# Mixer of a decoder layer: the up projection of 752 tokens as seven block products instead of eight

## The chip, the cores and the metric

One core of a Trainium2 chip runs the whole kernel. The time is the device time of one execution in microseconds; the number compared is the median of several runs.

## What is computed

One step of a decoder layer for 1024 prompt tokens and 64 sampled tokens (8 sequences of 8), width 1024. The change touches only the last part, the channel mixer, which reads the normalised activations `h2`:

```python
up = jnp.einsum('btd,df->btf', h2, lp['w_up'])             # 1024 -> 6144 = gate | value
up_c, new_ffn_buf = causal_dwconv(up, ffn_buf, lp['ffn_conv_w'], lp['ffn_conv_b'])   # width 3
act = jax.nn.gelu(up_c[..., :D_FF]) * up_c[..., D_FF:]     # D_FF = 3072
x = x + jnp.einsum('btf,fd->btd', act, lp['w_down'])       # then a final RMSNorm
```

All values are fp32. The kernel splits each operand of a large product into a high part (rounded to the matmul's type) and a low part (the rest), and adds three matmuls: high by high, high by low, low by high.

## The kernel before

`mixer` keeps the residual stream `x2` and the split activations `h2_hi`, `h2_lo` (128 partitions x 8 blocks of the width x 1088 tokens) in SBUF. It walks over 24 pairs: pair j is 128 gate columns (p = 0) and the 128 value columns that belong to them (p = 1). Three pairs (`GF = 3`) make a turn, eight turns the mixer.

TensorE (L2419 to L2444): for each pair and p three units, one for each chunk of tokens (384, 384, 320); a unit is 8 blocks x 3 matmuls into one of six PSUM banks (L2432). After the second unit of a turn stands the down projection of the turn before (`down`, L2380): nine tiles of 128 tokens, two halves each of 512 columns, nine matmuls a half (L2412), banks 6 and 7 in alternation. A transpose (L2377) turns the last convolution inputs, which are outputs too.

ScalarE splits the high parts of the weights (L2455, L2494), multiplies each unit out of PSUM by the convolution's last tap with its bias (L2511), computes gelu (L2473) and the activation's high part (L2479). VectorE forms the low parts of the weights (L2576, L2615), adds the other two taps unit by unit (L2637 to L2657), multiplies gate and value (L2670), forms the activation's low part (L2590) and adds the down projection to `x2` (L2566). SP loads weights one block ahead, three buffers in turn, and stores the states. GpSimd does nothing in the mixer. The order of each engine's in-order queue is the list `turn`; SP, TensorE, ScalarE and VectorE run it as a hardware loop for turns 1 to 6. The first two units of the first pair are computed in the stage before (L1840). In the last turn the adds are followed by the final norm, tile by tile (L2532 to L2552).

## Time and profile before

| | us |
|---|---|
| median of 3 runs | 1938.87 (1938.35 to 1943.27) |
| span of the profiled execution | 1936.0 |
| TensorE busy | 1887.3 (97%) |
| VectorE busy | 1278.9 (66%) |
| ScalarE busy | 868.7 (45%) |
| mixer, from TensorE's first matmul of L2432 to the end | 1080.2 to 1936.0 |

Each row of the section below is a line of the profiler's page or of an answer from the trace. Busy time on TensorE counts overlapping matmuls, so the distance of their starts has to be taken from the chain. The chain is followed back from the last instruction: at each step to what released it or to the instruction ahead on its engine.

### The profile page before, as it was taken

How to read it: one execution, taken by the hardware profiler on the slowest of the kernel's cores; microseconds unless marked ns; L12 is line 12 of the kernel's file. 1: busy time of each engine (PE TensorE's matmuls, PEld its weight loads, DVE VectorE, ACT ScalarE, POOL GpSimd, SP SyncE). 2: the span in 40 equal slices, each digit the busy share in tenths (PEclk: the TensorE clock that was granted, in tenths of full speed). 3: DMA queues.
4: the chain of work that ended last, by engine and by line, in shares of the span. 5: the costliest groups of instructions: out<-in, count | busy, mean ns of one | idle time of the engine just before them, and what ended most of it. 6: DMA issues, size and time to landing. Idle time of an engine off the chain costs nothing. (4 is left out here: it accounts for less than half of the span.)

```text
span 1936.0 us, 37599 instructions
## 1 busy us (share of the span) xinstructions
PE 1887.3 (97%) x13112; PEld 1712.6 (88%) x13112; DVE 1278.9 (66%) x2835; ACT 868.7 (45%) x1686; POOL 43.7 (2%) x78
## 2 busy tenths in 40 slices
PE   6999999999999999979999999999999999999998
PEld 6999999999999999956665999989898999999896
DVE  6776767676767676875544774748475665748476
ACT  6766657575757474743343431313031322314033
POOL 0000000000000000031100000000000000000000
PEclk9999999999999999989999999999999999999999
DMA  6421211111212122399994220202021111102012
GB/s 200 154 63 50 66 50 59 54 54 52 63 46 64 45 60 72 134 343 370 377 347 164 66 65 24 77 11 77 11 66 33 55 44 45 55 23 76 11 46 105
DMA packets 166409, 182.86 MB, mean 94 GB/s; under 512 B 9542, under 2 KB 138534, under 8 KB 166294
## 3 DMA queue, kind: packets, MB, share of 16 engines
q1 hardware_dynamic: 165081, 180.66, 28.3%
q8 instruction: 55, 0.90, 0.2%
q10 hardware_dynamic: 1212, 0.81, 0.1%
q14 instruction: 61, 0.49, 0.1%
HBM read 162.49 MB, written 24.20 MB: 96 GB/s over the span
## 5 line engine op out<-in xcount | busy, mean ns | idle before, releaser
L1298 PE MATMUL ps<-h_hi,w_hi 128*128 128x384 f32 (+1 forms) x1152 | 386.6, 336 | 5.0 <-DVEq L1013 3.4
L1298 PE MATMUL ps<-h_hi,w_lo 128*128 128x384 f32 (+1 forms) x1152 | 376.5, 327 | 0.0
L1298 PE MATMUL ps<-h_lo,w_hi 128*128 128x384 f32 (+1 forms) x1152 | 376.4, 327 | 0.0
L2432 PE MATMUL ps<-h_hi,f_w_hi 128*128 128x320 f32 (+1 forms) x1136 | 370.7, 326 | 0.8 <-PEq L1587 0.8
L2432 PE MATMUL ps<-h_hi,f_w_lo 128*128 128x320 f32 (+1 forms) x1136 | 370.4, 326 | 0.0
L2432 PE MATMUL ps<-h_lo,f_w_hi 128*128 128x320 f32 (+1 forms) x1136 | 370.2, 326 | 0.0
L2511 ACT ACTIVATE yc<-ps,f_prm 128x384 f32<-128x384 f32 x144 | 93.3, 653 | 556.6 <-PE ps L2432 382.8
L2412 PE MATMUL ps<-d_hi,act 128*128 128x512 f32 x816 | 257.1, 390 | 0.5 <-issue 0.5
L1298 PEld LDWEIGHTS ps<-h_hi,w_hi 128*128 128x128 f32 x1152 | 217.2, 189 | 9.0 <-issue 4.0
L1298 PEld LDWEIGHTS ps<-h_lo,w_hi 128*128 128x128 f32 x1152 | 217.1, 188 | 0.6
L1298 PEld LDWEIGHTS ps<-h_hi,w_lo 128*128 128x128 f32 x1152 | 216.8, 188 | 0.0
L2432 PEld LDWEIGHTS ps<-h_hi,f_w_hi 128*128 128x128 f32 x1136 | 213.2, 188 | 1.5 <-issue 1.1
L2432 PEld LDWEIGHTS ps<-h_lo,f_w_hi 128*128 128x128 f32 x1136 | 213.2, 188 | 0.3
L2432 PEld LDWEIGHTS ps<-h_hi,f_w_lo 128*128 128x128 f32 x1136 | 213.2, 188 | 0.0
L2566 DVE TENSOR_TENSOR x<-x,ps 128x512 f32<-128x512 f32 x144 | 97.9, 687 | 139.1 <-PE ps L2412 136.6
L2412 PEld LDWEIGHTS ps<-d_hi,act 128*128 128x128 f32 x816 | 153.2, 188 | 32.8 <-issue 0.7
L2412 PE MATMUL ps<-d_lo,act 128*128 128x512 f32 x432 | 168.2, 389 | 0.0
L2637 DVE SCALAR_TENSOR_TENSOR yc<-ps,f_prm,yc 128x383 f32<-128x383 f32 x144 | 82.2, 571 | 82.6 <-ACT yc L2511 80.4
L965 ACT ACTIVATE E<-E,nmx 128x256 f32<-128x256 f32 (+7 forms) x128 | 98.1, 769 | 14.7 <-DVE nmx L1241 10.1
L1237 DVE CUSTOM_DVE_ANT_0 E<-ps,bias 128x256 f32<-128x256 f32 (+7 forms) x128 | 91.4, 752 | 18.9 <-PE ps L1386 18.2
L2412 PEld LDWEIGHTS ps<-d_lo,act 128*128 128x128 f32 x432 | 81.1, 188 | 16.7
L838 ACT ACT_TABLE_LOAD x72 | 92.4, 1283 | 3.2
(320 smaller groups left out, 2894.0 us busy)
## 6 DMA issues: line engine op xcount, KB each, us to landing
k<-in_cache_k SPq DMA_DIRECT2D x64, 512.0 KB, 6.5
vr<-in_cache_v SPq DMA_DIRECT2D x60, 512.0 KB, 6.4
w_raw<-in_w_in SPq DMA_DIRECT2D x48, 512.0 KB, 3.9
f_raw<-in_w_up SPq DMA_DIRECT2D x48, 512.0 KB, 3.9
f_raw<-in_w_down SPq DMA_DIRECT2D x24, 512.0 KB, 3.7
bias<-bias_tiles_dram SPq DMA_DIRECT2D x8, 576.0 KB, 3.8
merged_dram<-mg SPq DMA_DIRECT2D x8, 544.0 KB, 2.7
wo_raw<-in_w_out SPq DMA_DIRECT2D x8, 512.0 KB, 5.8
```

The lines of the kernel that those rows point to most:

```text
L838: act.preload_act_table_set(TABLE_AT[s[0]][TURN.index(s)])
L965: act.activation(E[i][:, 0:n], E[i][:, 0:n], ACT.Exp, bias=nmx[:, i:i + 1], accum_out=den[:, i:i + 1]).then_inc(exp_done, 1)
L1237: dve.tensor_tensor_reduce(out=halves(E[i], j), in0=scores(i, j, first), in1=halves(bias, j, c0), scale=1.0, scalar=-3e38, op0=ALU.add, op ...
L1298: last_ = pe.matmul(bank(s)[:, 0:n], w[:, W_SLOT[g], k, :], x[:, k, off:off + n], start=(k == 0 and i == 0), stop=(k == KT - 1 and i == 2))
L2412: l_ = pe.matmul(ps[:, down_bank(e), :], a, w[:, j, 512 * hf:512 * (hf + 1)], start=(j == 0 and i == 0), stop=(j == GF - 1 and i == len(pa ...
L2432: l_ = pe.matmul(ps[:, e % 6, 0:n], w[:, p, k, :], x[:, k, off:off + n], start=(k == 0 and i == 0), stop=(k == KT - 1 and i == 2))
L2511: act.activation(yc[:, e % 3, 0:n], ps[:, e % 6, 0:n], ACT.Identity, bias=prm[:, p, FCONV_W:FCONV_W + 1], scale=prm[:, p, FCONV_W - 1:FCON ...
L2566: dve.tensor_tensor(x2, x2, ps[:, down_bank(e), :], ALU.add).then_inc(add_done, 1)
L2637: link(dve.scalar_tensor_tensor(out=y[:, 1:np_], in0=x[:, 0:np_ - 1], scalar=w[1], in1=y[:, 1:np_], op0=ALU.mult, op1=ALU.add))
```

## The change

A turn is now two pairs (`GF = 2`, twelve turns, pairs k = 2f and 2f + 1). Pairs 0 and 1 are computed as before. For the others (k = 2 to 23) the tokens are cut in 752 = 2 x 376 and the remaining 336. The 336 are computed as before (`chunk_2`, groups c2g and c2v, 24 matmuls each). For the 752, the pair's weights are a 2 x 2 matrix of blocks: A11, A12 the gate columns with the first and second half of the width, A21, A22 the value columns. The tokens are the other matrix: B11, B12 the first half of the width for tokens 0 to 375 and 376 to 751, B21, B22 the second half. The product takes seven block products instead of eight (Winograd's form), each of 4 blocks x 3 matmuls of 376 columns:

P1 = A11 B11, P2 = A12 B21, P3 = S4 B22, P4 = A22 Tc, P5 = S1 Ta, P6 = S2 Tb, P7 = S3 (B22 - B12)

with four sums of weights per pair, S3 = A11 - A21, S1 = A21 + A22, S2 = A22 - S3, S4 = A12 - S2, made by VectorE in place of the loaded blocks, split by ScalarE (high) and VectorE (low) like the blocks; and three sums of tokens made and split once, while pairs 0 and 1 are computed (`token_step`, `token_low`, `high_tokens`; B22 - B12 takes the place of B12). ScalarE copies P1 out of PSUM into a row buffer; seven additions on VectorE (`combine`: u2, c11, u3, c21, c22, u4, c12) build the four quarters of the two output rows from there.

The convolution now runs over a whole row of 1104 columns in SBUF (prompt and, for each sequence, two state columns and eight tokens), two VectorE instructions for each p; GpSimd copies the states in and out of the row. The chunk's columns are copied from PSUM into the row by ScalarE.

The down projection of turn f - 1 stands behind the fifth product (P1, P2, P4, P6, P7) of the turn's first pair; its half tiles are six matmuls into three banks in turn, in the last turn six banks. In the last pair c2g and c2v come behind the products. The high parts of S2 and S3 lie in the slots of A21 (which only c2v reads). ScalarE, VectorE, GpSimd and SP are unrolled; TensorE keeps a loop over turns 2 to 10. A weight block is loaded when P3 of the pair two before has ended, two down rows when the down projection before has.

The diff, cut to the queues' orders and to what they call:

```diff
-GF = 3
+GF = 2
 NG = DFF // 128 // GF
-NUP = 6 * GF
-STATES_AT_UNIT = ("U", 0, 0, 2)
+NJ = GF * NG
+HK = KT // 2
+CH = 376
+C2 = 2 * CH
+NY = SEQ + DEC_B * (2 + DEC_T)
+LEAD = 640
+BLOCKS = {"A11": (0, 0), "A12": (0, HK), "A21": (1, 0), "A22": (1, HK)}
+SUMS = {"S3": ("A11", "A21", "A11", "subtract"), "S1": ("A21", "A22", "A21", "add"),
+        "S2": ("A22", "S3", "A22", "subtract"), "S4": ("A12", "S2", "A12", "subtract")}
+HOME = {"S3": "A11", "S1": "A21", "S2": "A22", "S4": "A12"}
+PLAIN_GROUPS = ("g0", "g1", "v0", "v1", "c2g", "c2v")
+GROUPS = ("c2g", "c2v", "P1", "P2", "P4", "P6", "P7", "P5", "P3")
+LAST_GROUPS = ("P1", "P2", "P4", "P6", "P7", "P5", "P3", "c2g", "c2v")
+BANK_OF = {"g0": 0, "g1": 1, "v0": 2, "v1": 3, "c2g": 5, "c2v": 6,
+           "P1": 0, "P2": 1, "P4": 2, "P6": 3, "P7": 4, "P5": 0, "P3": 1}
+ADDS = {"u2": ("11", "P6", "add", "12"), "c11": ("11", "P2", "add", "11"), "u3": ("12", "P7", "add", "22"),
+        "c21": ("22", "P4", "subtract", "21"), "c22": ("22", "P5", "add", "22"), "u4": ("12", "P5", "add", "12"),
+        "c12": ("12", "P3", "add", "12")}
...
+            def load_raw(k):
+                if k >= NJ:
+                    return
+                if k == GF + 1:
+                    sp.wait_ge(block_lo, at_lo(1, 1, "A22"))
+                elif k > GF:
+                    sp.wait_ge(pe_done, at_pe(k - 2, "P3"))
+                for p in range(2):
+                    sp.dma_start(raw[k % 2][p], w_up[:, :, 128 * k + DFF * p:128 * (k + 1) + DFF * p])\
+                      .then_inc(raw_in[k % 2][p], 16)
+            def load_down(f):
+                for j in range(GF):
+                    sp.dma_start(d_raw[:, j, :], w_dn[:, GF * f + j, :]).then_inc(d_in[j], 16)
...
+            load_raw(1)
+            load_prm(0)
+            load_prm(1)
+            load_raw(2)
+            sp.wait_ge(tlo_done, 4)
+            load_down(0)
+            load_prm(2)
+            for f in range(1, NG):
+                load_raw(2 * f + 1)
+                store_states(f - 1)
+                load_prm(2 * f + 1)
+                sp.wait_ge(dn_done, 2 * NT * f)
+                load_down(f)
+                load_raw(2 * f + 2)
+                load_prm(2 * f + 2)
...
+            def states(k):
+                pool.wait_ge(prm_in[k % GF], 16 * (k // GF + 1))
+                for p in range(2):
+                    if k:
+                        pool.wait_ge(cv_done[p], nth(k - 1))
+                    pool.tensor_copy(samples(p)[:, :, 0:2],
+                                     prm[k % GF][:, p, FCONV_W + 1:FROW].rearrange("p (b t) -> p b t", b=DEC_B))\
+                        .then_inc(state_in[p], 1)
+            def new_states(k):
+                if k % GF == 0 and k:
+                    pool.wait_ge(st_t, k // GF)
+                for p in range(2):
+                    pool.wait_ge(c2_copied[p], nth(k))
+                    pool.tensor_copy(stc[:, GF * (k % GF) + p, 0:2], row[p][:, SEQ:SEQ + 2])
+                    pool.tensor_copy(stc[:, GF * (k % GF) + p, 2:NST].rearrange("p (b t) -> p b t", b=DEC_B),
+                                     samples(p)[:, :, DEC_T:DEC_T + 2]).then_inc(stc_done[p], 1)
...
+            def product(f, j, name):
+                k = 2 * f + j
+                last = isinstance(k, int) and k == NJ - 1
+                first = isinstance(k, int) and k == GF
+                plain = {"P1": "A11", "P2": "A12", "P4": "A22"}
+                total = {"P6": "S2", "P7": "S3", "P5": "S1", "P3": "S4"}
+                x_hi, x_lo = {"P1": (token(c.h2_hi, "B11"), token(c.h2_lo, "B11")),
+                              "P2": (token(c.h2_hi, "B21"), token(c.h2_lo, "B21")),
+                              "P3": (token(c.h2_hi, "B22"), token(c.h2_lo, "B22")),
+                              "P7": (token(c.h2_hi, "B12"), token(c.h2_lo, "B12")),
+                              "P5": (t_hi[:, 0, :, :], t_lo[:, 0, :, :]), "P6": (t_hi[:, 1, :, :], t_lo[:, 1, :, :]),
+                              "P4": (t_hi[:, 2, :, :], t_lo[:, 2, :, :])}[name]
+                if name in plain:
+                    hi, lo = weight(w_hi, plain[name]), weight(w_lo, plain[name])
+                    pe.wait_ge(block_lo, at_lo(k, j, plain[name]))
+                else:
+                    hi, lo = sum_hi(total[name], last), sum_lo(j, total[name])
+                    pe.wait_ge(sum_lo_done, at_sum_lo(k, j, total[name]))
+                if first and name in ("P4", "P7"):
+                    pe.wait_ge(tlo_done, 3 if name == "P4" else 4)
+                if name == "P5":
+                    pe.wait_ge(s11_copied, nth_sum(k))
+                elif name == "P3":
+                    pe.wait_ge(added, at_add(k, j, "c11"))
+                elif first:
+                    if BANK_OF[name] < 4:
+                        pe.wait_ge(plain_copied, 4 + BANK_OF[name] + 1)
+                else:
+                    for done in {"P1": ("c22", "u4"), "P2": ("c12",), "P4": ("c21",), "P6": ("u2",), "P7": ("u3",)}[name]:
+                        pe.wait_ge(added, at_add(k - 1, 1 - j, done))
+                split_product(BANK_OF[name], CH, hi, lo, x_hi, x_lo, range(HK)).then_inc(pe_done, 1)
...
+                chunk_2(f, 0, 0)
+                chunk_2(f, 0, 1)
+                product(f, 0, "P1")
+                product(f, 0, "P2")
+                product(f, 0, "P4")
+                product(f, 0, "P6")
+                turn_states(f - 1, 7)
+                product(f, 0, "P7")
+                down(f - 1)
+                product(f, 0, "P5")
+                product(f, 0, "P3")
+                last = isinstance(f, int) and f == NG - 1
+                if not last:
+                    chunk_2(f, 1, 0)
+                    chunk_2(f, 1, 1)
+                product(f, 1, "P1")
+                product(f, 1, "P2")
+                product(f, 1, "P4")
+                product(f, 1, "P6")
+                product(f, 1, "P7")
+                product(f, 1, "P5")
+                product(f, 1, "P3")
+                if last:
+                    chunk_2(f, 1, 0)
+                    chunk_2(f, 1, 1)
...
+            def high_sum(k, name):
+                if k < GF or k >= NJ:
+                    return
+                last = k == NJ - 1
+                act.wait_ge(sum_done, at_sum(k, name))
+                if last and name in ("S2", "S3"):
+                    act.wait_ge(pe_done, at_pe(k - 1, "P3"))
+                elif name in ("S2", "S3"):
+                    act.wait_ge(pe_done, at_pe(k, "c2v"))
+                elif k > GF:
+                    act.wait_ge(pe_done, at_pe(k - 1, "P5" if name == "S1" else "P3"))
+                act.activation(sum_hi(name, last), raw_block(k, name), ACT.Copy).then_inc(sum_hi_done, 1)
...
+            def turn(f):
+                k = 2 * f
+                if f > 1:
+                    high_block(k - 1, "A21")
+                    high_sum(k - 1, "S1")
+                    high_sum(k - 1, "S4")
+                    taps(k - 2, 0)
+                    taps(k - 2, 1)
+                    gelu(k - 2)
+                    high_sum(k - 1, "S2")
+                    high_sum(k - 1, "S3")
+                high_block(k, "A11")
+                if f > 1:
+                    copy_chunk_2(k - 1, 0)
+                    high_part(k - 2)
+                high_block(k, "A12")
+                if f > 1:
+                    first_copy(k - 1)
+                    copy_chunk_2(k - 1, 1)
+                high_block(k, "A22")
+                high_block(k, "A21")
+                if f > 1:
+                    taps(k - 1, 0)
+                high_down(f - 1)
+                taps(k - 1, 1)
+                gelu(k - 1)
+                high_sum(k, "S2")
+                copy_chunk_2(k, 1)
+                high_sum(k, "S3")
+                first_copy(k)
+                high_part(k - 1)
+                high_block(k + 1, "A12")
+                high_sum(k, "S1")
+                copy_chunk_2(k, 0)
+                high_block(k + 1, "A11")
+                high_sum(k, "S4")
+                high_block(k + 1, "A22")
+                state_rows(f - 1, 7)
+            def last_pair():
+                k = NJ - 1
+                high_block(k, "A21")
+                high_sum(k, "S1")
+                high_sum(k, "S4")
+                high_sum(k, "S3")
+                high_sum(k, "S2")
+                taps(k - 1, 0)
+                taps(k - 1, 1)
+                gelu(k - 1)
+                first_copy(k)
+                high_part(k - 1)
+                high_down(NG - 1)
+                taps(k, 1, 0, C2)
+                taps(k, 0, 0, C2)
+                gelu(k, 0, C2)
+                copy_chunk_2(k, 0)
+                taps(k, 0, C2, NY)
+                high_part(k, 0, LEAD)
...
+            def combine(k, name):
+                x, prod, op, y = ADDS[name]
+                dve.wait_ge(pe_done, at_pe(k, prod))
+                if name in ("u2", "c11"):
+                    dve.wait_ge(s11_copied, nth_sum(k))
+                else:
+                    dve.wait_ge(added, at_add(k, k % GF, {"u3": "u2", "c21": "u3", "c22": "u3", "u4": "u2", "c12": "u4"}[name]))
+                at = [row[int(z[0]) - 1][:, 2 + CH * (int(z[1]) - 1):2 + CH * int(z[1])] for z in (y, x)]
+                dve.tensor_tensor(at[0], at[1], ps[:, BANK_OF[prod], 0:CH], ALU.add if op == "add" else ALU.subtract)\
+                   .then_inc(added, 1)
+            def conv(k, p, t0=0, t1=NY, i=0):
+                w = [prm[k % GF][:, p, n:n + 1] for n in range(FCONV_W)]
+                y = y_of(p, k % GF)[:, t0:t1]
+                dve.wait_ge(y_done[p], nth(k) + i)
+                dve.scalar_tensor_tensor(out=y, in0=row[p][:, 1 + t0:1 + t1], scalar=w[1], in1=y, op0=ALU.mult,
+                                         op1=ALU.add).then_inc(tap_done[p], 1)
+                dve.wait_ge(tap_done[p], nth(k) + i)
+                dve.scalar_tensor_tensor(out=y, in0=row[p][:, t0:t1], scalar=w[0], in1=y, op0=ALU.mult, op1=ALU.add)\
+                   .then_inc(cv_done[p], 1)
...
+            def plain_body():
+                for i in range(5):
+                    token_step(i)
+                token_low(0)
+                token_step(5)
+                token_step(6)
+                low_block(1, "A11")
+                low_block(1, "A12")
+                conv(0, 0)
+                low_block(1, "A21")
+                low_block(1, "A22")
+                conv(0, 1)
+                token_low(1)
+                multiply(0)
+                token_step(7)
+                token_step(8)
+                token_low(2)
+                low_part(0)
+                token_low(3)
+                conv(1, 0)
+            def turn(f):
+                k = 2 * f
+                if f == 1:
+                    low_block(k, "A11")
+                    low_block(k, "A12")
+                    weight_sum(k, "S3")
+                    low_block(k, "A22")
+                    low_block(k, "A21")
+                    weight_sum(k, "S1")
+                    weight_sum(k, "S2")
+                    weight_sum(k, "S4")
+                conv(k - 1, 1)
+                low_sum(k, "S2")
+                multiply(k - 1)
+                low_sum(k, "S3")
+                low_down(f - 1)
+                low_part(k - 1)
+                combine(k, "u2")
+                combine(k, "c11")
+                low_block(k + 1, "A11")
+                add(f - 1, 0)
+                low_sum(k, "S4")
+                add(f - 1, 1)
+                add(f - 1, 2)
+                weight_sum(k + 1, "S3")
+                add(f - 1, 3)
+                combine(k, "u3")
+                low_block(k + 1, "A22")
+                add(f - 1, 4)
+                add(f - 1, 5)
+                add(f - 1, 6)
+                low_sum(k, "S1")
+                add(f - 1, 7)
+                add(f - 1, 8)
+                add(f - 1, 9)
+                add(f - 1, 10)
+                low_block(k + 1, "A21")
+                add(f - 1, 11)
+                weight_sum(k + 1, "S1")
+                add(f - 1, 12)
+                low_block(k + 1, "A12")
+                add(f - 1, 13)
+                add(f - 1, 14)
+                add(f - 1, 15)
+                add(f - 1, 16)
+                weight_sum(k + 1, "S2")
+                add(f - 1, 17)
+                combine(k, "c21")
+                weight_sum(k + 1, "S4")
+                combine(k, "c22")
+                combine(k, "u4")
+                combine(k, "c12")
+                low_sum(k + 1, "S1")
+                conv(k, 0)
+                conv(k, 1)
+                low_sum(k + 1, "S3")
+                multiply(k)
+                low_sum(k + 1, "S4")
+                low_sum(k + 1, "S2")
+                if f == NG - 1:
+                    low_part(k)
+                    low_down(f)
+                low_block(k + 2, "A11")
+                if f < NG - 1:
+                    low_part(k)
+                low_block(k + 2, "A12")
+                combine(k + 1, "u2")
+                weight_sum(k + 2, "S3")
+                combine(k + 1, "c11")
+                combine(k + 1, "u3")
+                low_block(k + 2, "A21")
+                low_block(k + 2, "A22")
+                combine(k + 1, "u4")
+                weight_sum(k + 2, "S1")
+                if f == NG - 1:
+                    combine(k + 1, "c21")
+                    combine(k + 1, "c22")
+                    combine(k + 1, "c12")
+                    return
+                combine(k + 1, "c12")
+                weight_sum(k + 2, "S2")
+                combine(k + 1, "c21")
+                weight_sum(k + 2, "S4")
+                combine(k + 1, "c22")
+                conv(k + 1, 0)
```


## Rows read from the trace of the kernel before

**Rows 1.** the header of the page: busy time and share of each engine
```profile
PE 1887.3 (97%) x13112; PEld 1712.6 (88%) x13112; DVE 1278.9 (66%) x2835; ACT 868.7 (45%) x1686; POOL 43.7 (2%) x78
```

**Rows 2.** the chain that ended last: start us, us, engine, line, count
```profile
1151.56 35.40 PE ps L2412 x156
1186.96 3.52 PE ps L2432 x24
1190.48 0.11 PE ps L2377
1190.59 67.65 PE ps L2432 x408
...
1889.97 0.49 issue
```

**Rows 3.** a turn's window: us, busy us (count) by engine, granted clock
```profile
1190.00:1297.00 107.00, 107.00 (x594) 100.84 (x592) 68.36 (x162) 27.69 (x46) 0.00 (x0) 1.00 0.15 46
```

**Rows 4.** VectorE in order of time: start us, us, instruction, [idle before]
```profile
1231.12 1.22 DVE L2576 TENSOR_TENSOR f_w_lo<-f_raw,f_w_hi 128x1024 fp32r<-128x1024 f32 x1
1232.26 0.17 DVE L2633 COPY f_prm<-fprm 128x20 f32 x1
...
1233.16 0.62 DVE L2637 SCALAR_TENSOR_TENSOR yc<-ps,f_prm,yc 128x383 f32<-128x383 f32 x1 [0.74 <-ACT yc L2511]
1233.82 0.62 DVE L2639 SCALAR_TENSOR_TENSOR yc<-ps,f_prm,yc 128x382 f32<-128x382 f32 x1
...
1245.85 0.56 DVE L2670 TENSOR_TENSOR yc<-yc,gl 128x384 f32<-128x384 f32 x1 [0.23 <-DVE f_carry L2649]
1246.32 1.22 DVE L2615 TENSOR_TENSOR d_lo<-f_raw,d_hi 128x1024 fp32r<-128x1024 f32 x1
```

**Rows 5.** groups by shape in the mixer, VectorE: count, busy us, mean ns
```profile
L2566 DVE TENSOR_TENSOR x<-x,ps 128x512 f32<-128x512 f32 x144 | 97.9, 687 | 139.1 <-PE ps L2412 136.6 <-DMA gl<-in_norm_final 1.4 <-DVE f_carry L2649 0.9
L2576 DVE TENSOR_TENSOR f_w_lo<-f_raw,f_w_hi 128x1024 fp32r<-128x1024 f32 x46 | 56.2, 1223 | 15.4 <-issue 10.6 <-DVE f_stc L2663 4.1
L2552 DVE SCALAR_TENSOR_TENSOR f_raw<-x,y_st,gl 128x1024 f32<-128x1024 f32 x8 | 10.3, 1285 | 0.3
```

**Rows 6.** groups by shape in the mixer, ScalarE
```profile
L2511 ACT ACTIVATE yc<-ps,f_prm 128x384 f32<-128x384 f32 x96 | 63.7, 671 | 237.6 <-DVE f_prm L2633 154.7 <-PE ps L2432 63.7 <-issue 19.1
L2455 ACT ACTIVATE f_w_hi<-f_raw 128x1024 fp32r<-128x1024 f32 x46 | 48.3, 1050 | 0.0
L2473 ACT ACTIVATE gl<-yc 128x384 f32<-128x384 f32 x48 | 24.8, 517 | 9.8 <-DVEq L2667 9.7
```

**Rows 7.** DMA issues: KB each, median us to landing
```profile
f_raw<-in_w_up SPq DMA_DIRECT2D x48, 512.0 KB, 3.9
```

**Rows 8.** where the mixer starts, TensorE and VectorE in order of time
```profile
1080.17 0.39 PE L2432 MATMUL ps<-h_hi,f_w_hi 128*128 128x320 f32 x1 [0.81 <-PEq L1587]
1080.47 0.91 DVE L2579 MEMSET x<- 64x1024 f32 x1 [0.27 <-issue]
```

**Rows 9.** TensorE idle elsewhere: its row, and windows with the granted clock
```profile
834.38 4.88 PE L1722 MATMUL ps<-k,qd 32*32 32x256 f32 x147 [4.78 <-PEq L597]
836.00:838.00 2.00, 2.00 (x83) 0.50 0.99 356
1928.70:1934.00 5.30, 0.00 (x0) 1.00 0.35 90
```

**Rows 10.** VectorE in the last down projection, in order of time
```profile
1915.87 0.15 DVE L2548 RECIPROCAL y_st<-y_st 128x1 f32<-128x1 f32 x1
...
1918.59 0.16 DVE L2548 RECIPROCAL y_st<-y_st 128x1 f32<-128x1 f32 x1
```

**Rows 11.** GpSimd's groups and a VectorE group beside them (sampled stage)
```profile
L1605 POOL TENSOR_TENSOR wo_lo<-wo_raw,wo_hi 128x1024 fp32r<-128x1024 f32 x4 | 10.9, 2737 | 12.3 <-ACT wo_hi L1927 12.3
L1600 POOL COPY p_new<-P 128x8 f32<-128x8 f32 x7 | 1.3, 190 | 75.3 <-ACT P L1906 75.3
...
L2088 DVE TENSOR_TENSOR wo_lo<-wo_raw,wo_hi 128x1024 fp32r<-128x1024 f32 x4 | 9.0, 2286 | 0.7 <-ACT wo_hi L1927 0.7
```

More of the change, by code:

```diff
@@ L2204, in mixer @@
[L2204 to L2214 removed]
+    w_hi, w_lo = c.f_w_hi, c.f_w_lo
```

732 lines of the change are left out of this document (410 added, 322 removed).

## Prediction

> **What bounds the kernel now.** I read the page's header first: TensorE is busy for 97% of the span, VectorE for 66% and ScalarE for 45% [rows 1]. As pipelined matmuls always look busy, I went on to the chain of waits over the mixer. It is TensorE from 1080 us to the end: a turn of three pairs is 67.65 + 3.52 us of up projection and 35.40 us of down projection, and six such turns follow each other without a hole [rows 2]. Only 0.49 us of waiting stands ahead of the last down projection. So what counts is the number of matmuls times the time from one start to the next (the pitch). The chain gives it by shape: 24 matmuls of 320 columns in 3.52 us (146.7 ns), 156 of 512 in 35.40 us (226.9 ns) [rows 2]. The line through the two is 0.418 ns a column and 13 ns fixed: 174 ns at 384, 170.4 at 376, 153.6 at 336. Check: 12 units of 24 at 384 and 5 at 320 give 67.7 us; the chain has 67.65. A matmul's own duration overlaps the next one's and is not what it costs. Granted clock in the steady turns: 1.00, the level of 2.4 GHz [rows 3].
>
> **The arithmetic of the change.** Per pair before: 96 matmuls at 384 and 48 at 320 are 16.70 + 7.04 = 23.74 us. Per changed pair: 7 products of 12 at 376 are 14.31 us, 48 at 336 are 7.37 us, together 21.69. Gain 2.05 us, for 22 pairs 45.0 us. The down projection has the same matmuls in smaller turns (104 of 512 columns, 23.6 us); four more transposes at 0.11 us [rows 2] add 0.4 us.
>
> **VectorE and ScalarE per turn.** A turn is now two pairs: on TensorE 2 x 21.69 + 23.6 + 0.1 = 67.1 us. VectorE's prices: a 1024-column tensor_tensor is followed by the next after 1.14 us, a 384-column one after 0.47 us [rows 4], so 512 columns 0.60 us, 1104 columns 1.23 us. A scalar_tensor_tensor is 1285 ns at 1024 [rows 5], so 1.37 us at 1104, and 0.04 us more if the next waits on it [rows 4]. Added per turn: 24 block operations (low parts of eight blocks, eight sums, their eight low parts) 14.5 us; low parts of two down rows 2.3; 18 adds at 0.61 11.0; 14 combines at 376 columns 7.0; four convolutions of two whole-row taps 10.8; multiply 2.5; low part of the activation 2.6. Sum 50.7 us, 76% of the turn (before: 68.4 us in 107 [rows 3]). ScalarE, from 1050 ns at 1024 and 517 at 384 columns [rows 6], comes to some 26 us. Neither is full, so I cost them at nothing where the order of the in-order queues lets TensorE run on.
>
> That order decides, so I followed a turn from its start T = 0 (end of P3 of the pair k-1). TensorE: two chunk units to 7.4, P1 to 9.4, P2, P4 and P6 to 15.6, P7 to 17.85, down projection to 41.5, P5 and P3 to 45.6, chunk units of k+1 to 52.9, its P1, P2, P4 to 59.1, P6, P7, P5, P3 to 67.1. **First narrow place: the down projection at 17.85 wants the low activation of k-1.** VectorE does c12, two sums, c21 and c22 to 2.9, the four taps to 8.3, low_sum S2, multiply, low_sum S3, low_down and low_part to 14.4. Slack 3.4 us. Behind low_down's wait stand low_part and the combines of k; behind copy_chunk_2 on ScalarE, which waits for the last tap, stands high_sum S3, free from 8.7 and wanted through its low part at 15.8 (P7). **Second: P6 of k+1 at 59.1 wants the low part of S2.** high_sum S2 and S3 may start only when c2v has ended (52.9), as their high parts lie in the A21 slots that it reads; behind them in order come low S3, multiply, low S4, low S2: 0.15 + 1.15 + 0.60 + 1.22 + 0.60 + 0.69 = 4.4 us of the 6.15 us that P1, P2 and P4 give. Slack 1.7 us. Elsewhere in the turn: each of 18 half tiles (1.36 us) has three banks, and VectorE's 17 us of adds and interposed block work fit in the 23.6; the loads of pair k+1, on SP behind the parameter load, go out at T = 0 and land after 3.9 us alone [rows 7], two of them before 8, wanted at 12; those of k+2 go out behind the two down rows at 45.6 and are wanted at 55. The state stores move behind load_raw and ahead of the next down rows, with 25 us to spare. So ten steady turns cost no stall: 0.
>
> **The ends.** At the start nine token steps and low parts of 1504 columns (1.64 to 1.75 us each on VectorE) stand ahead of low_block(1). VectorE starts 0.3 us behind TensorE and has a 0.9 us memset first [rows 8]; eight such operations and two blocks end 16.3 us behind TensorE's start, whose work of pair 0 lasts 15.4 us: stall 0.9. Pair 2's first blocks wait for ScalarE, which has the last plain copies in front: they are split 2.6 us after pair 1 ends. Start: 3.5 us, all of it fetched back if ScalarE is quicker, 7 if each wait costs 0.2 us more. In the last pair no chunk units stand between P3(22) and P1(23), so the cover of the second narrow place is gone: S2's low part comes behind four ScalarE splits, two taps rows (1.27 us each) [rows 6], conv(22,0), conv(22,1), low S3, multiply and low S4, 11.5 us behind P3(22); P1, P2, P4 cover 6.15: stall 5.3 us. The last down projection then waits 1.4 us for the first 640 activation columns (before: 0.5). Idle that long may cost the clock: TensorE once stood 4.78 us and worked at a granted 0.50, the level of 1.2 GHz, through 838 us, while after 1928.7 the clock held until 1934 [rows 9]. Bounds 0 and 2 us (half of the 4 us that it worked at that level); I take 1, as the two places disagree. At the end a tile is 2.72 us on TensorE (twelve at 226.9) instead of 4.08, and add, add, reciprocal and scaling take VectorE the same 2.72 us [rows 10]. It starts with 1.6 us of arrears and the last norm comes 5.9 us behind TensorE's last matmul instead of 3.75: +2.2.
>
> **Sum.** -45.0 + 0.4 (transposes) + 3.5 + 5.3 + 0.9 (the last wait, 1.4 for 0.5) + 1.0 + 2.2 = -31.7 us. The profiled execution of before spans 1936.0 us and the median of the runs is 1938.87, 2.9 us above. 1936.0 - 31.7 = 1904.3 in the profile, 1907 as a median.
>
> **Unknown costs.** GpSimd has no work in the mixer now; it gets six small copies a pair. Their nearest row is 190 ns [rows 11]. The same group shows that a 1024-column tensor_tensor of VectorE beside a GpSimd tensor_tensor of that size took 2286 ns, against 1223 ns without one [rows 5, 11]. Twelve copies a turn, each holding VectorE up by its own length, are 2.3 us of VectorE's 16 us of free time; the bounds of this term are 0 and 2.3 us a turn (a gain is excluded, no VectorE work is taken by them that was dense), and I take 0, as none of the twelve is bound to fall into the 4.4 us chain. The Trainium skill, page "SBUF — State Buffer", section "SBUF: two separate sides", says that VectorE with two inputs in SBUF and GpSimd exclude each other for a whole instruction. The doubling agrees with that rule. By the rule at its worst six copies of 0.2 us stand in the second chain of each turn, which makes it 5.6 us, still under the 6.15 that cover it; so the sum is the same by rule and by row. Second unknown: an extra wait between instructions. Where a VectorE instruction waited on the one before and a semaphore step lay between, the gap was 0.23 us [rows 4]; where nothing was awaited it was negative. Bounds per turn 0 and 71 instructions x 0.23 = 16.3 us, on VectorE; I take 0 for the same reason as above: most waits are long satisfied.
>
> **The rivals.** *A small stall in every turn.* If the waits of the second chain cost 0.23 us on each of its six steps, it is 5.8 us, still under 6.15; with GpSimd's copies in it, it is over by 1 to 2 us. Eleven turns: +11 to +22 us, 1918 to 1929. For it: only 1.7 us of slack; against: VectorE has free time right ahead of it. *VectorE becomes the bound, slower than before.* 50.7 + 16.3 + 2.3 = 69.3 us against TensorE's 67.1; a turn of 70.0 us cancels the 31.7 us (31.7 / 11 = 2.9 us a turn), that is, from 0.24 us behind each of its 71 instructions; at 0.3 us it is a turn of 74.3 us, 7.2 us too long, 1986 us. For it: VectorE is 76% full on paper and every instruction has one to four waits. Against: the dense stretches of now show start after start without gap. *The ends cost nothing:* the last pair's stall falls away, because TensorE has queued matmuls or ScalarE's taps are early: 1907 - 5.3 - 1.0 - 3.5 = 1897. *It doesn't do what it says:* if matmuls of 376 columns had no lower price than those of 384 before, or product groups carried 0.1 us of sequencing each, 14 groups a turn would give back 15 us: 1922; the 9-matmul groups of the down projection show no such cost [rows 2].
>
> **How the numbers follow.** Forecast as summed 0.50; small stall in every turn 0.20; ends free 0.10; group cost 0.05; VectorE bound and slower 0.10; stalls that just cancel 0.05. The predicted time is 1907. The range takes in all but the last two: 1896 to 1929. A measurement of this kernel can tell some 0.3% (6 us) from no change: faster 0.84, within 0.05, slower 0.11.
>
> **What would show it.** Right: in the profile after, TensorE's chain has steady turns of 67.1 us (11 of them in the mixer, 84 matmuls of 376 and 48 of 336 columns a pair), pitches of 170 and 154 ns; a first stall of about 1 us and one of 2.6 near 1096 and 1120 us, one of 5 us in the last pair; VectorE at 50 to 55 us a turn. Wrong: turns of 69 us and idle time ahead of P6 released by VectorE's low_sum (second chain), or ahead of the down projection (first chain); VectorE instructions with a gap behind each; tensor_tensor at 512 columns over 0.75 us with GpSimd beside it; a granted clock under 1 in the steady turns.

## The result, and the profile after

The changed kernel takes 1923.87 us (median of 4 runs, 1920.68 to 1924.98) against 1938.66 for the kernel before (1938.35 to 1943.27): ratio 0.9918, 95% interval 0.9902 to 0.9934, that is 0.7 to 1.0% faster. The forecast was 1907 with a range of 1896 to 1929. So the sign and the range held, but half of the gain is missing. The profiled execution spans 1922.3 us (before 1936.0): 13.7 us gained where the sum said 31.7.

The header of the page of the kernel after, which answers to [rows 1]:

```profile
PE 1863.5 (97%) x12852; PEld 1678.9 (87%) x12852; DVE 1356.7 (71%) x2389; ACT 934.9 (49%) x1790; POOL 104.2 (5%) x224
```

TensorE is still the engine that is always busy; VectorE has 78 us more work and is still far from full. The chain of waits of the kernel after (start us, us, engine, line, count), which answers to [rows 2]:

```profile
1123.78 0.45 DVE f_w_lo L2941
...
1124.30 0.69 DVE f_w_lo L2941
...
1125.09 17.45 PE ps L2518 x96
1142.54 0.11 PE ps L2511
1142.64 2.07 PE ps L2518 x12
1144.71 24.32 PE ps L2640 x104
1169.03 41.84 PE ps L2518 x252
1210.87 0.11 PE ps L2511
```

A turn is what lies between two transposes (L2511): 1210.87 - 1142.54 = 68.33 us, and the prediction had 67.1. It is made of TensorE alone, without a wait. The down projection shows it most plainly: 104 matmuls in 24.32 us are 233.8 ns each, where the same matmuls took 226.9 [rows 2]. What TensorE did wait for in the whole mixer of the kernel after (us in total, times, longest):

```profile
PE ps L2518 <- DVE f_slo L2962: 5.3, 1, 5.3
PE ps L2518 <- DVE f_w_lo L2941: 2.9, 2, 2.5
PE ps L2640 <- issue: 1.3, 1, 1.3
PE ps L2518 <- PEq L1587: 0.8, 1, 0.8
```

These are the stalls of the prediction, at its places and nearly at its sizes: 5.3 for 5.3, 0.4 and 2.5 for 0.9 and 2.6, 1.3 for 1.4. None is in a steady turn. One turn's window, which answers to [rows 3] (us, busy us and count of PE, PEld, DVE, ACT, POOL, then granted clock):

```profile
1210.00:1279.00 69.00, 69.00 (x375) 64.17 (x374) 51.76 (x72) 23.71 (x39) 5.14 (x12) 1.00 0.16 47
```

VectorE 51.8 us for 50.7 summed, ScalarE 23.7 for 26, and the clock is at its upper level: so neither a small stall in every turn nor a fallen clock explains the 1.24 us. Windows behind the two long stalls of the kernel after (same columns), which answer to [rows 9], show where the clock did fall, to 0.50, the level of 1.2 GHz:

```profile
1126.00:1128.00 2.00, 2.00 (x8) 2.00 (x8) 1.97 (x4) 2.00 (x3) 0.00 (x0) 0.50 0.50 130
1128.00:1130.00 2.00, 2.00 (x13) 2.00 (x13) 1.97 (x3) 1.28 (x2) 0.00 (x0) 0.92 0.03 8
...
1866.00:1868.00 2.00, 0.00 (x0) 0.00 (x0) 2.00 (x3) 1.17 (x3) 0.00 (x0) 0.50 0.00 0
1868.00:1870.00 2.00, 1.95 (x6) 1.95 (x7) 1.93 (x3) 1.93 (x3) 0.00 (x0) 0.50 0.00 0
1870.00:1872.00 2.00, 2.00 (x8) 2.00 (x8) 1.70 (x2) 0.00 (x0) 0.00 (x0) 0.50 0.00 0
1872.00:1874.00 2.00, 2.00 (x12) 2.00 (x11) 1.00 (x2) 0.00 (x0) 0.00 (x0) 0.89 0.00 0
```

After 2.5 us of idle time TensorE starts 8 matmuls in 2 us, then 13. The groups of the mixer in the kernel after (count, busy us, mean ns, idle before), which answer to [rows 5] and [rows 11]:

```profile
L2919 DVE TENSOR_TENSOR x<-x,ps 128x512 f32<-128x512 f32 x216 | 147.5, 686 | 91.1 <-PE ps L2640 84.4
L2981 DVE TENSOR_TENSOR f_row<-f_row,ps 128x376 f32<-128x376 f32 x154 | 81.5, 543 | 64.1 <-PE ps L2518 63.6
...
L2487 POOL COPY f_row<-words 128x16 f32<-128x16 f32 x24 | 18.0, 752 | 404.8 <-DVE f_ya L2992 404.8
L2497 POOL COPY f_stc<-f_row 128x2 f32<-128x2 f32 x48 | 17.0, 353 | 172.8 <-ACT f_row L2726 86.6 <-PE ps L2511 86.2
```

VectorE's prices held (686 ns for 687). GpSimd's copies, two of their four kinds here, take 309 to 752 ns, not 190, and still cost nothing: among TensorE's waits above is none on them.

### The profile page after: what moved, and what is told of

Same layout as the page of the kernel before. It is cut to its first block and busy times, and to the rows that moved or that the text cites. A ratio compares the mean times of both kernels' runs of the same rounds, so it can differ in the third digit from the quotient of the medians.

```text
span 1922.3 us, 35948 instructions
## 1 busy us (share of the span) xinstructions
PE 1863.5 (97%) x12852; PEld 1678.9 (87%) x12852; DVE 1356.7 (71%) x2389; ACT 934.9 (49%) x1790; POOL 104.2 (5%) x224
## 5 line engine op out<-in xcount | busy, mean ns | idle before, releaser
L2640 PE MATMUL ps<-d_hi,act 128*128 128x512 f32 x816 | 263.7, 397 | 1.3 <-issue 1.3
L2518 PE MATMUL ps<-h_hi,f_w_lo 128*128 128x336 f32 (+3 forms) x692 | 226.4, 327 | 0.0
L2919 DVE TENSOR_TENSOR x<-x,ps 128x512 f32<-128x512 f32 x216 | 147.5, 686 | 91.1 <-PE ps L2640 84.4
L2518 PE MATMUL ps<-h_hi,f_w_hi 128*128 128x336 f32 (+3 forms) x608 | 197.8, 325 | 3.7 <-DVE f_w_lo L2941 2.9
L2518 PE MATMUL ps<-h_lo,f_w_hi 128*128 128x336 f32 (+3 forms) x608 | 197.6, 325 | 0.0
L2702 ACT ACTIVATE f_s_hi<-f_raw_b 128x512 fp32r<-128x512 f32 x11 | 7.0, 633 | 283.1 <-PE ps L2518 283.1
L2518 PEld LDWEIGHTS ps<-h_hi,f_w_lo 128*128 128x128 f32 x692 | 130.5, 189 | 0.6
L2981 DVE TENSOR_TENSOR f_row<-f_row,ps 128x376 f32<-128x376 f32 x154 | 81.5, 543 | 64.1 <-PE ps L2518 63.6
L2518 PEld LDWEIGHTS ps<-h_hi,f_w_hi 128*128 128x128 f32 x608 | 114.7, 189 | 4.5 <-DVE f_w_lo L2941 3.4
L2518 PEld LDWEIGHTS ps<-h_lo,f_w_hi 128*128 128x128 f32 x608 | 114.8, 189 | 0.0
```

The costliest lines, as they stand in the source:

```text
L2518: l_ = pe.matmul(ps[:, bank, 0:n], w[:, k, :], x[:, k, :], start=(at == 0 and i == 0), stop=(at == len(ks) - 1 and i == 2))
L2640: l_ = pe.matmul(ps[:, down_bank(f, e), :], a, w[:, j, 512 * hf:512 * (hf + 1)], start=(j == 0 and i == 0), stop=(j == GF - 1 and i == len ...
L2702: act.activation(sum_hi(name, last), raw_block(k, name), ACT.Copy).then_inc(sum_hi_done, 1)
L2919: dve.tensor_tensor(x2, x2, ps[:, down_bank(f, e), :], ALU.add).then_inc(add_done, 1)
L2981: dve.tensor_tensor(at[0], at[1], ps[:, BANK_OF[prod], 0:CH], ALU.add if op == "add" else ALU.subtract)\
```

## The question, and four accounts of it

The turn is longer by 1.24 us of pure matmul time. The theory that I formed on seeing this (the theory of addresses below): the pitch of a matmul depends on where its operands lie in SBUF. In the kernel before every tile begins at a multiple of 256 bytes from every other and every chunk of tokens too (1536 and 3072 bytes); in the kernel after the down weights lie at 122496, the activations at 138880 with rows of 9024 bytes, and the chunks of tokens begin 1504 and 3008 bytes into a row. Rivals: the denser traffic of VectorE, ScalarE and GpSimd; the shorter groups (6 matmuls with one semaphore, for 9); and the prediction's own small rival, that 376 columns cost no less than 384. The first experiments touch the kernel before alone, where traffic and groups stay as they are.

## Experiments on the addresses, in the kernel before

**Streamed operand moved by 128 bytes.**

```diff
-    d_hi = sb("d_hi", [128, GF, D], F32R, 98304)
-    d_lo = sb("d_lo", [128, GF, D], F32R, 110592)
-    act2 = sb("act2", [128, GF, 2 * NTOK], F32R, 122880)
+    d_hi = sb("d_hi", [128, GF, D], F32R, 98432)
+    d_lo = sb("d_lo", [128, GF, D], F32R, 110720)
+    act2 = sb("act2", [128, GF, 2 * NTOK], F32R, 123392)
```

> The kernel before, with nothing changed but addresses: the two down-projection weight tiles (what the matmuls stream) start 128 bytes later in each partition, as they lie in the kernel after; what stands behind them moves by 512 bytes. Theory (addresses): the longer matmuls of the kernel after come from where its operands lie, and not from what the other engines do. If it is the streamed operand, a down-projection matmul here takes 230 to 236 ns instead of 226.9, and the kernel 4 to 11 us more (1248 such matmuls). Rival (traffic of VectorE, ScalarE and GpSimd, or the shorter groups of six): 226.9 ns and 1938.9 us, unchanged.

Measured: 1946.78 us, ratio 1.0038 (1.0026 to 1.0049), 7.4 us more. The chain of this kernel against [rows 2]:

```profile
1153.20 36.40 PE ps L2412 x156
1189.60 3.51 PE ps L2432 x24
1193.11 0.11 PE ps L2377
1193.22 67.62 PE ps L2432 x408
```

The up projection is as before (67.62 for 67.65), the down projection 36.40 for 35.40: 233.3 ns. Nothing but an address changed, so traffic and group length are not needed for an effect of this size.

**Loaded operand moved by 448 bytes** (act2 at 123328).

> The kernel before, with nothing changed but addresses: the activation tile (what the down projection loads as weights) and what stands behind it start 448 bytes (act2) or 512 bytes later. Theory (addresses): if it is the loaded operand that counts, a down-projection matmul takes 230 to 236 ns instead of 226.9, and the kernel 4 to 11 us more; if only the streamed one counts, nothing changes. Rival (traffic or groups): 226.9 ns and 1938.9 us.

Measured: 1943.23 us, 1.0018 (1.0009 to 1.0028); 35.71 us for 156, 228.9 ns. The direction was right, the size below what I expected: the loaded operand counts too, by 2 ns.

**Which of the two, or their distance?** Four more places, again with addresses alone changed. Expected:

> The kernel before with both operands of the down projection 128 bytes later: the weight tiles by 128, the activation tile and what is behind it by 640 (128 more than a multiple of 512). Theory A (each operand's own address decides): 233 ns or more a matmul, as with the streamed operand alone, 1946 us. Theory B (only the distance between the streamed and the loaded operand counts): 226.9 ns and 1939.3 us.

> The kernel before with the down projection's weight tiles 64 bytes later (where 128 gave 233.3 ns). If any step off the old place costs the same: 233 ns and 1946 us. If the size of the step counts: between 226.9 and 233.3.

> The kernel before with the down projection's weight tiles 256 bytes later. The rows of the normalized tokens are 4352 bytes, 256 more than a multiple of 512, and show no longer matmuls in either half of them, so if the same holds here the step of 256 costs nothing: 226.9 ns and 1939.3 us. If only multiples of 512 are free: 233 ns and 1946 us.

> The kernel before with the down projection's weight tiles 384 bytes later. If the pattern repeats every 256 bytes, this is the step of 128 again: 233.3 ns and 1946 us. If it is the distance to a multiple of 512 on either side, likewise. If it doesn't repeat, anything else, down to 226.9 ns.

The chain of the kernel with both operands moved:

```profile
1155.39 35.39 PE ps L2412 x156
```

All of them side by side. The distance is what the activation tile starts behind the weight tile, compared with the kernel before, modulo 256 bytes; the pitch is the chain's time for 156 matmuls divided by 156:

| weights moved by | activations moved by | distance mod 256 | chain us | ns a matmul | ratio (95%) |
|---|---|---|---|---|---|
| 0 | 0 | 0 | 35.40 | 226.9 | |
| 128 | 640 | 0 | 35.39 | 226.9 | 0.9995 (0.9985 to 1.0005) |
| 256 | 512 | 0 | 35.40 | 226.9 | 0.9997 (0.9987 to 1.0006) |
| 0 | 448 | 192 | 35.71 | 228.9 | 1.0018 (1.0009 to 1.0028) |
| 64 | 512 | 192 | 35.72 | 229.0 | 1.0009 (0.9999 to 1.0018) |
| 128 | 512 | 128 | 36.40 | 233.3 | 1.0038 (1.0026 to 1.0049) |
| 384 | 512 | 128 | 36.40 | 233.3 | 1.0037 (1.0023 to 1.0052) |

Theory B stands and A falls: with both moved by 128 the loss is gone. What counts is the distance between the streamed and the loaded operand, modulo 256 bytes; the worst of the places tried is half of that. By whole times the step of 64 isn't clear of noise (its interval reaches 0.9999); it rests on the pitch, which is the same as at 448.

**The cut of the tokens alone.**

```diff
+UP_CHUNKS = [(0, 376), (376, 376), (752, 336)]
-                        off, n = CHUNKS[cc]
+                        off, n = UP_CHUNKS[cc]
```

The first two chunks of the first pair are made in the stage before the mixer, with the old cut, and the two don't fit together there, so these columns come out wrong; of the work nothing is left out. The waits for the low activations were moved to whole chunks.

> The kernel before with the 1088 tokens of the up projection cut at 376 and 752 instead of 384 and 768. Nothing else changes, VectorE's and ScalarE's work neither. The columns that TensorE streams are the same, so by the line of 13 ns and 0.418 ns a column (170.4 ns at 376, 153.6 at 336) the kernel takes 1939 us, within 1 us. Theory (addresses, the chunks now start 1504 and 3008 bytes into a row): 172 ns or more at 376 and 155.8 at 336, as in the kernel after, which is 3 to 7 us more over 2304 and 1152 matmuls. Rival (traffic): 170.4 and 153.6 ns, no change.

Measured: 1954.99 us, 1.0082 (1.0065 to 1.0099), 15.6 us more, twice the dearest expectation. Its chain:

```profile
1154.84 35.38 PE ps L2415 x156
1190.22 3.75 PE ps L2435 x24
1193.96 0.11 PE ps L2380
1194.07 68.58 PE ps L2435 x408
```

At 336 columns a matmul takes 3.75 / 24 = 156 ns. The 408 are five units at 336 and twelve at 376, so (68.58 - 5 x 3.75) / 288 = 173.0 ns at 376. The kernel before has 174 at 384 by its line: eight columns less bring almost nothing. From one transpose to the next a turn costs 1.14 us more, eight turns 9.1 us. The rest is a part that I had not meant: TensorE now stands 5.0 us ahead of the last down projection (before 0.49) for the moved waits, and its clock falls there, which says nothing on the question. The same VectorE and ScalarE work as before and yet the pitches of the kernel after: the traffic theory falls for the up projection as well. It isn't the distance alone here. The first chunk begins at byte 0 of its rows, at a distance of 0; the second begins 1504 bytes in. The first matmuls of a unit of each, and of the unit of 336 behind them, in the same kernel:

```profile
1218.03 0.33 PE L2435 MATMUL ps<-h_hi,f_w_hi 128*128 128x376 f32 x1
...
1222.18 0.34 PE L2435 MATMUL ps<-h_hi,f_w_hi 128*128 128x376 f32 x1
...
1226.34 0.32 PE L2435 MATMUL ps<-h_hi,f_w_hi 128*128 128x336 f32 x1
```

The unit at distance 0 takes 4.15 us for 24 matmuls, 172.9 ns each, the other 4.16, 173.3. So at 376 columns the length of the row carries the loss, and the distance next to nothing. In the unit at distance 0 the trace has steps of 170 and 177 ns in turn: the line's price comes, but only every second time. A row of 376 or 336 columns (1504, 1344 bytes) isn't a multiple of 256 bytes, one of 384 or 320 is. The 336 columns always begin at byte 3008, a distance of 192, so for their 2 ns the runs don't tell length from distance.

## Experiments on the kernel after

**Aligned down projection.**

```diff
-    d_hi = sb("d_hi", [128, GF, D], F32R, 122496)
+    d_hi = sb("d_hi", [128, GF, D], F32R, 122880)
-    NA = NY + 2 * NS + SEQ
-    act2 = sb("act2", [128, GF, NA], F32R, 138880)
+    HI = 1280
+    NA = HI + SEQ
+    act2 = sb("act2", [128, GF, NA], F32R, 139264)
```

d_lo goes to 131072, and x2 and what lies above it 608 bytes up (more for the token sums); half of the DMA scratch of 4096 bytes makes the room.

> The kernel after, nothing changed but addresses: the two down-projection weight tiles and the activation tile (its rows are padded by 192 bytes) begin at multiples of 512 bytes from where the kernel's own tiles begin, as they did in the kernel before, and everything above them moves up to make the room. Theory (addresses): a matmul of the down projection takes 226.9 ns again instead of 233.8, a down projection 23.6 us instead of 24.3, and the kernel 8 to 8.6 us less (1248 matmuls): 1915 to 1916. Rival (part of the 6.9 ns is the other engines' traffic or the shorter groups of six): 229 ns or more, 1918 us or more.

Measured: 1915.75 us (0.9882, 0.9866 to 0.9898), 8.1 less than the kernel after. (The 1923.87 of that kernel were taken with the kernel before at 1938.66, these with it at 1939.22, so differences between the two have some 0.6 us of play beside their noise.) Single matmuls of the down projection in time order (start us, us), kernel after and then this one; two of x2 and one of x1 make three:

```profile
1147.12 0.63 PE L2640 MATMUL ps<-d_hi,act 128*128 128x512 f32 x2
1147.59 0.40 PE L2640 MATMUL ps<-d_lo,act 128*128 128x512 f32 x1
...
1148.53 0.63 PE L2640 MATMUL ps<-d_hi,act 128*128 128x512 f32 x2
```

```profile
1145.47 0.62 PE L2641 MATMUL ps<-d_hi,act 128*128 128x512 f32 x2
1145.93 0.39 PE L2641 MATMUL ps<-d_lo,act 128*128 128x512 f32 x1
...
1146.83 0.62 PE L2641 MATMUL ps<-d_hi,act 128*128 128x512 f32 x2
```

From one group of six to the next it is 1148.53 - 1147.12 = 1.41 us before the move and 1146.83 - 1145.47 = 1.36 after it, 227 ns each as in [rows 2]. VectorE's, ScalarE's and GpSimd's work is the same in both: traffic and group length carry none of the 6.9 ns. From the first of the 104 to the product behind them it is 23.69 us in a steady turn for 24.32, a mean of 227.8 ns, as the groups at the sample rows stay at 231 to 233.

**The cut at 384,** on top of that:

```diff
-CH = 376
+CH = 384
```

> The same with the tokens cut at 384 and 768 instead of 376 and 752, so 768 tokens go as seven products and 320 in the last chunk. Theory (addresses): 84 product matmuls a pair at 173.3 ns instead of 172.3, which costs 1.9 us over 22 pairs, and 48 of the last chunk at 146.7 instead of 155.8, which gives 9.6: 7.7 us less than with the aligned down projection alone, 1907 to 1908.5. Rival (the line of 13 ns and 0.418 ns a column, whatever the addresses): 173.8 and 146.9 ns against 170.4 and 153.6, which is 0.8 us less than 1915.5. Rival (VectorE, whose operations get longer by 2%, takes it back in a new wait): idle time of TensorE in the steady turns, where there was none.

Measured: 1907.85 us (0.9839, 0.9826 to 0.9853), 7.9 less again, as the address theory had it (7.7) and not the line (0.8). The turn says so without the ends: 0.61 us less, where the theory had 0.70 and the line 0.07. Two transposes one turn apart, in the kernel after, with the aligned down projection, and with both:

```profile
1210.71 0.27 PE L2511 MATMUL ps<-ident,f_stc 128*72 128x128 f32 x1
...
1279.04 0.27 PE L2511 MATMUL ps<-ident,f_stc 128*72 128x128 f32 x1
```

```profile
1207.81 0.27 PE L2512 MATMUL ps<-ident,f_stc 128*72 128x128 f32 x1
...
1275.54 0.27 PE L2512 MATMUL ps<-ident,f_stc 128*72 128x128 f32 x1
```

```profile
1205.27 0.27 PE L2512 MATMUL ps<-ident,f_stc 128*72 128x128 f32 x1
...
1272.39 0.27 PE L2512 MATMUL ps<-ident,f_stc 128*72 128x128 f32 x1
```

68.33, 67.73 and 67.12 us. The last is the turn of the prediction. No new wait stands in the steady turns.

**The start.** ScalarE and VectorE take the first blocks of pair 2 earlier:

```diff
                 copy_chunk_2(1, 0)
+                high_block(2, "A11")
+                high_block(2, "A12")
                 taps(1, 0)
                 copy_chunk_2(1, 1)
```

> The kernel after; ScalarE makes the high parts of the first two blocks of pair 2 ahead of its copy of pair 1's last chunk, and VectorE their low parts ahead of the convolution of pair 1. Theory: the wait of 2.5 us before the first chunk of pair 2 goes, and so does the fall of the clock to 0.50 for 3 us behind it (1.85 us): 4.3 us less than the kernel after, 1919.5. Rival (the fall of the clock has nothing to do with that idle time): 2.5 us less and the clock still falls there. Rival (the convolution moved back makes a later sum late): a new wait before the fifth product of pair 2, under 2 us gained.

Measured: 1918.11 us (0.9889, 0.9873 to 0.9904), 5.8 less; by the traces, from the mixer's first matmul to the first transpose, 55.5 us for 59.7, so 4.2. Windows of this kernel across the place, shortly behind pair 1:

```profile
1120.00:1122.00 2.00, 2.00 (x15) 2.00 (x14) 1.03 (x3) 2.00 (x5) 0.32 (x2) 1.00 0.39 135
1122.00:1124.00 2.00, 2.00 (x16) 2.00 (x15) 0.94 (x2) 1.21 (x4) 0.00 (x0) 1.00 0.98 358
```

Without the idle time the clock stays at the upper level: there the stall of 2.5 us had cost 4.2. But the fall isn't bound to come. The kernel with the aligned down projection has the same stall at the same place, and its clock held:

```profile
1124.25 0.39 PE L2519 MATMUL ps<-h_hi,f_w_hi 128*128 128x336 f32 x1 [2.52 <-DVE f_w_lo L2942]
```

```profile
1124.00:1126.00 2.00, 1.75 (x11) 1.78 (x12) 1.97 (x5) 2.00 (x3) 0.20 (x1) 1.00 1.13 313
1126.00:1128.00 2.00, 2.00 (x15) 2.00 (x14) 1.97 (x4) 2.00 (x3) 0.00 (x0) 1.00 0.16 42
```

From the mixer's first matmul to the first transpose it takes 58.3 us: 1.4 less than the kernel after with the fall, 2.8 more than this kernel without the stall. Of the four profiled kernels with this stall the clock fell in three (the kernel after, the one with the sums of the last pair moved, the one with the cut at 384). Why it held in the fourth isn't shown.

**The last pair.** In the last turn VectorE makes the low parts of the sums ahead of the convolutions of pair 22:

```diff
                 low_sum(k + 1, "S1")
+                if f == NG - 1:
+                    low_sum(k + 1, "S3")
+                    low_sum(k + 1, "S4")
+                    low_sum(k + 1, "S2")
                 conv(k, 0)
                 conv(k, 1)
```

> The kernel after; in the last pair VectorE makes the low parts of the sums S3, S4 and S2 ahead of the convolutions of pair 22, not between and behind them. The theory of the prediction is that the fifth product of the last pair waits for VectorE's order alone: the idle time of 5.3 us before it goes to under 1 us, and with it the fall of the clock behind it (product to chunk in 15.6 us instead of 18.0), so 5.5 to 7.7 us less than the kernel after: 1916 to 1918.5 us. Rival (the sums are late by ScalarE, which needs the end of the pair before for its high parts, or the convolutions moved back become late for the last down projection): under 3 us gained, 1921 us or more.

Measured: 1921.24 us (0.9906, 0.9889 to 0.9922), 2.6 less, the rival's size. The one long wait of its mixer's end:

```profile
PE ps L2518 <- DVE f_row L2981: 3.4, 1, 3.4
```

The 5.3 us before P6 are gone, as said, but P3 now waits 3.4 us for a combine (L2981) that stands behind low_part and low_down on VectorE. I had counted neither in the expectation; the rival's two reasons weren't the cause, its size was.

**Everything together,** with the combines moved up and the last pair's tail in three pieces of tokens (on VectorE, shown to the second piece):

```diff
                 if f == NG - 1:
+                    combine(k + 1, "u2")
+                    combine(k + 1, "c11")
                     low_part(k)
                     low_down(f)
...
-                conv(k, 1, 0, C2)
-                conv(k, 0, 0, C2)
-                multiply(k, 0, C2)
+                conv(k, 0, 0, CH)
+                conv(k, 1, 0, CH)
+                combine(k, "u4")
+                multiply(k, 0, CH)
+                combine(k, "c22")
+                combine(k, "c12")
+                low_part(k, 0, 256)
+                conv(k, 0, CH, C2, 1)
```

> All of it together: aligned tiles and the cut at 384, the start reordered, the low parts of the last pair's sums ahead of the convolutions of pair 22, and the last pair's tail in three pieces of tokens instead of two, so that the last down projection begins on the first 256 tokens. By the terms: 1923.9 - 8.3 - 7.7 - 4.3 and 5 to 9 us at the end (5.3 idle, 2.4 clock, 1.3 wait, against up to 3 of new waits): 1895 to 1899 us. Rival (VectorE has 22 us of work between pair 22 and the last down projection, TensorE 21.5, so the end can't be had): 1901 to 1904.

Measured: 1902.09 us (0.981, 0.9796 to 0.9824), 37 us under the kernel before and 21.8 under the change as made; it beats both. It is outside my 1895 to 1899 and in the rival's range. The steady turns are 67.1 us, TensorE's stalls in the last pair are gone, and yet the end gave 3.9 us, not 5 to 9 (from the eleventh transpose to the last matmul 82.7 us, for 86.5 in the kernel with the cut at 384). Its chain:

```profile
1866.83 0.22 DVE act L3017
1867.05 1.21 DVE x L2927 x2
...
1868.28 1.15 ACT y_junk L2900 x2
...
1869.45 1.28 ACT L2903
...
1871.28 1.29 DVE y_yn L2919
```

The last down projection begins at 1859.4 us, but VectorE works on the activations until 1867 and only then starts on the sums and norms, 2.59 us a tile; from there to the end the chain goes through VectorE. TensorE is ahead and waits 2.8 us for it at the sample rows. The row of TensorE for that wait, in the same kernel:

```profile
1884.21 3.46 PE L2613 MATMUL ps<-x,y_fold 128*64 128x512 f32 x4 [2.81 <-issue]
```

By this chain, earlier matmuls alone would no longer end the kernel earlier; that was not tried.

## Why the prediction was right in sign and short in size

From the first matmul of the mixer to the last, the kernel before takes 1928.24 - 1080.17 = 848.1 us and the kernel after 1913.62 - 1082.66 = 831.0, which is 17.1 gained where the sum had 33.9 without the tail. The 16.8 us go as follows.

- **The pitch, the step that failed.** "The line through the two is 0.418 ns a column and 13 ns fixed ... 170.4 at 376, 153.6 at 336" was read from rows whose lengths are all multiples of 64 columns and whose operands lie at a distance of 0 modulo 256 bytes. In the kernel after they measured some 172.3 and 155.8: 84 x 1.9 + 48 x 2.2 ns are 0.27 us a pair, 5.8 us over 22. Shown for the 376 by the cut alone, and for both together by the cut at 384. The sign that the prediction had named for being right, turns of 67.1 us with pitches of 170 and 154 ns, did not come.
- **"The down projection has the same matmuls"** took 226.9 ns over unchanged. They measured 233.8: 1248 x 6.9 ns = 8.6 us. Shown by the seven places and by the aligned tiles, which gave 8.1 back. In the trace of that kernel a turn is 0.60 us shorter, 7.2 us for twelve; the mixer as a whole is 8.4 us shorter, of which 1.4 us are the clock that held at the start. Of both together, 14.4 us. With aligned tiles and the cut at 384 the kernel took 16.0 us less, more than the 14.4, since 320 columns are quicker than the line's 336.
- **The clock** was taken at 1 us, in the last pair only. It is 17.45 us for 15.75 behind the start's stall (1.7) and 17.98 for 15.75 in the last pair (2.2; 15.75 is 48 x 155.8 + 48 x 172.3 ns): 2.9 us more than taken. The place I didn't price had the 2.6 us stall right in the sum. Where the clock held behind the same stall, the same 96 matmuls took 15.85 us from start to start, for 17.29 in the kernel after: 1.4 of the 1.7 us are the clock. That of the last pair was not tried by itself.
- **The stalls** were sized right and in place: 9.5 us in the trace for 10.2 in the sum (3.5, 5.3 and 1.4), 0.7 us less. The last wait, which I took 0.9 longer than before, is 0.8 longer. So 14.4 + 2.9 - 0.7 = 16.6 of the 16.8 us are placed.
- **The tail** was taken at +2.2; it is 1922.3 - 1913.62 = 8.7 us behind the last matmul's start, for 7.8: +0.9.
- **The steady turns without a stall**, the two narrow places, VectorE's 50.7 us and the zero for GpSimd and for the extra waits all held; "VectorE becomes the bound" and "a small stall in every turn" didn't come. The slack of 1.7 us itself was not tried.
- Outside the sum: the mixer starts 2.5 us later in the profiled execution of after. In the kernels run here, whose earlier stages do the same work, it starts between 1078.7 and 1084.0 us, so this is no effect of the change. 16.8 + 2.5 - 1.3 (tail) is the missing 18.0.

The rival with 0.05, "it doesn't do what it says: if matmuls of 376 columns had no lower price than those of 384", had the right place in its first half. But its 1922 was the sum of its second half, 0.1 us for each of 14 groups a turn, and no such cost showed. The first half by the line's price is 84 x 3.3 ns a pair, some 6 us over 22 pairs, which gives 1913. That 1922 is so near to the 1923.87 is luck. I dismissed the rival by a row of the down projection, which was true for group cost and silent on row length. It is luck too that the range held: it had been made for stalls and for ends, and none of its bounds came from the pitch. One part stays open: in the kernel after the six matmuls of a group have distances of 0, 64 and 128 bytes in turn and average 233.8 ns, more than any of the distances tried alone (226.9 at 0, 233.3 at 128; 64 was not tried); why the mixture is dearer is not explained.

## What to carry to other kernels

A pitch read from a trace is that of the addresses and row lengths in it: when an edit changes tile offsets or a cut, keep the distance between streamed and loaded operand and the length of the streamed row at multiples of 256 bytes (of rows, 376 and 384 columns are what was told apart here), and look at the new pitch before anything else. A cut that saves columns but leaves that grid can be worth nothing: 376 cost what 384 did, and 384 then made the rest cheaper by 9 ns, 6.7 of them by the line for its 16 columns less. And price an idle stretch of TensorE with what its clock may lose behind it, from nothing: here 0 or 1.4 us behind 2.5, and 2.2 behind 5.3.

## What the runs showed of the hardware

- The pitch of a 512-column matmul of this kernel's type (fp32r) is 226.9, 229 or 233.3 ns for a distance of 0, 192 or 128 bytes modulo 256 between its streamed and its loaded operand, with the other engines' work unchanged. The Trainium skill, page "SBUF — State Buffer", section "Who interferes with whom", gives TensorE two independent read ports, one for each operand. If nothing but that counted, the distance would cost nothing. These runs don't agree: the same two tiles moved together cost nothing and moved apart cost up to 6.4 ns, and the measurement decides. What in the chip makes the distance count is not shown.
- A matmul of 376 columns takes 173 ns in the kernel cut at 376, at a distance of 0 too, one of 384 174 by the line of before; 336 take 156 and 320 146.7.
- 2.5 us of idle time brought TensorE's granted clock to 0.50 for the next 3 us or so in three of four profiled kernels, and the 2.5 us with their after-effect cost 4.2 us. In the fourth the clock stayed at 1.00 and they cost 2.8 us.
- GpSimd's copies took 309 to 752 ns in the mixer (the two kinds shown: 353 for 2 columns, 752 for 16), where the row for 8 columns in the sampled stage was 190.
